# Two pair steps in four SwiGLU layers: the sums for a pair made one step earlier on VectorE

## The chip, the cores and the metric

One NeuronCore of a Trainium2 chip runs the whole program. The metric is device time in microseconds (us): the median of three runs of the kernel before is 1792.37 us.

## The reference

Two transformer blocks follow each other on 256 tokens of width 1024, in float32. The first has a mixer of four branches and a mixture of experts with SwiGLU experts. The second has two layers, each with a SwiGLU feed-forward network (FFN) ahead of its mixer and one behind it: four FFNs in all, called `ffn0` to `ffn3` in the kernel. The change touches these alone. Of the reference this matters:

```python
D_FF = 2816
def second_block(x, norm_gains, ffn_w_gate, ffn_w_up, ffn_w_down, ...):
    for layer in range(DEPTH_2):
        ...
        f = swiglu(rms_norm_2(x, g[0]), ffn_w_gate[layer, 0], ffn_w_up[layer, 0], ffn_w_down[layer, 0])
        x = x + 0.5 * rms_norm_2(f, g[1])
        ...
        f = swiglu(rms_norm_2(x, g[4]), ffn_w_gate[layer, 1], ffn_w_up[layer, 1], ffn_w_down[layer, 1])
        x = x + 0.5 * rms_norm_2(f, g[5])
```

`swiglu(h, g, u, d)` is `(silu(h @ g) * (h @ u)) @ d`.

## The kernel before

**Steps and units.** An FFN runs in 11 steps (s = 0 to 10) of 256 hidden columns each. The weights come from HBM as units of 128 x 2048 float32 (1 MB), which SyncE loads in order into `ring`, a ring of 5 places. A place is loaded anew when the unit in it has been split (or, for the first two units of a pair, when TensorE is done with what was made of it). Step s uses two gate/up units, 3s-1 and 3s, and one down unit, 3s+4.

**Splits.** TensorE multiplies in a float32 form of reduced precision, so each operand is a high part and a low part, and each product is three matmuls. ScalarE copies a unit's high part (`split` at L994) into a slot of `w_a` or `w_b`, of which there are four, as soon as TensorE has used the unit that was in the slot; VectorE then subtracts it for the low part (`split` at L1718). Both engines take the units in order: three splits to a step.

**A plain step on TensorE.** `gate_up(s, 0)` (24 matmuls into bank 4, token half 0), `turn(s-1)` (four transposes of the hidden values), `gate_up(s, 1)` (24 matmuls into bank 5), then the down product of the step before (`down_tile(s-1, 0)` and `(s-1, 1)`, 24 matmuls, L3449 to L3451). Ahead of the down product `down_ready(s-1)` waits for the semaphore `hid_done`.

**What the others do for it.** ScalarE makes `silu` (L1391) of each half; VectorE multiplies it with the other half (`hid_made`, L2336); after the turn ScalarE copies the high part (`hid_in`, L1431) and VectorE makes the low part (`hid_left`, L2343), which raises `hid_done`.

**Pairs.** `PAIRS = (3, 7)`: steps 3 and 4, and steps 7 and 8, are done together by Winograd's form of Strassen's product, with seven block products (`product`, L3483 to L3485) in the place of eight. For that VectorE makes sums of the inputs once for each FFN (`x_whole` L2351, `x_sums` L2357 to L2362, low parts in `x_left` L2392), and for each pair sums of the weight units b11, b21, b12, b22 in place in the ring: t1 (L2371), t3 (L2373), t2 (L2378), t4 (L2380), and the low part of t2 (`ring_left`, L2385). ScalarE makes the high parts of the input sums (`x_sums_high`, L1395) and of t2 (`pair_ahead`, L1401). The second product of a pair (m6) waits for `sum_ready("t2_lo_i")`, the low part of t2.

**The order.** Each engine runs its own program in order; the orders are written out by hand in the loops of `gated`. VectorE counts all these sums in one semaphore, `ffn_dve`, whose values follow the list `FFN_DVE`. On VectorE the input sums are spread over step 1 (`x_whole` after `hid_left`, `x_sums` between the last two splits, `x_left` at the end). The weight sums are in step 2 (and step 6 for the second pair): t1 and t3 after `hid_left`, t2, t4 and t2's low part after the second `hid_made`.

Of the kernel before, what the change touches and what calls it, by code (L numbers as in the profile page):

```python
# [8 lines left out]
ACT = mybir.ActivationFunctionType  # L9
ALU = mybir.AluOpType  # L10
# [13 lines left out]
RING = 5  # L24
# [28 lines left out]
PAIRS = (3, 7)  # L53
# [217 lines left out]
def build(nc, x, gains, stream, small_1, cmp_w1, small_2, consts, slots, out):  # L271
# [3 lines left out]
    with ExitStack() as ctx:  # L275
# [393 lines left out]

        FFNS = ["ffn0", "ffn1", "ffn2", "ffn3"]  # L670
        PAIR_DVE = ["t1", "t3", "t2", "t4", "t2_lo", "u2", "t4_lo", "u3", "c21", "t1_lo", "w", "c12", "c22"]
        FFN_DVE = ["x_raw", "s1", "s2", "s3", "s4", "s_lo"] + [f"{step}_{i}" for i in range(len(PAIRS)) for step in PAIR_DVE]
        FFN_ACT = ["s_hi"] + [f"{step}_{i}" for i in range(len(PAIRS)) for step in ("t2_hi", "m1", "t4_hi", "t1_hi")]
        FFN_PE = [f"{step}_{i}" for i in range(len(PAIRS)) for step in ("m6", "m7", "m4", "m5")]

# [281 lines left out]
        def _(act):  # L957
# [414 lines left out]
            def gated(name):  # L1372

                last = STEPS[name] - 1

                def split_at(n):
                    at = in_order(name, n)
                    if at is not None:
                        split(*at)

                def silu(s, t):
                    if s == 0:
                        act.wait_ge(S("rn"), 2 * NB[name] + t + 1)
                    if t == 0:
                        act.wait_ge(S("gu_0"), tops_done(name, s))
                    else:
                        act.wait_ge(S("unit_used"), D_UNITS[name] + place_A(name, s) + 2)
                    silu_of(bank[4 + t], t)

                def silu_of(src, t):  # L1390
                    act.activation(sil[:, t, :], src[:, 0:UC], ACT.Silu, scale=rn[:, t:t + 1]).then_inc(S("silu"), 1)  # L1391

                def x_sums_high():
                    act.wait_ge(S("ffn_dve"), ffn_at(FFN_DVE, name, "s4"))
                    act.activation(xs_hi[:, :, :, :], x_sum, ACT.Copy).then_inc(S("ffn_act"), 1)  # L1395

                def pair_ahead(i, s):
                    if i:
                        act.wait_ge(S("ffn_pe"), ffn_at(FFN_PE, name, f"m5_{i - 1}"))
                    act.wait_ge(S("ffn_dve"), ffn_at(FFN_DVE, name, f"t2_{i}"))  # L1400
                    act.activation(sum_hi[:, :], ring[:, pair_units(name, s)[0] % RING, :], ACT.Copy).then_inc(S("ffn_act"), 1)  # L1401

                def pair(i, s):
                    b11, b21, _, _ = pair_units(name, s)
                    act.wait_ge(S("unit_used"), b11 + 1)
                    act.activation(m_1, bank[4][:, :], ACT.Copy).then_inc(S("ffn_act"), 1)
                    hid_in(s - 1, range(0, 2))
                    split_at(3 * s + 3)
                    act.wait_ge(S("ffn_dve"), ffn_at(FFN_DVE, name, f"t4_{i}"))
                    act.wait_ge(S("ffn_pe"), ffn_at(FFN_PE, name, f"m6_{i}"))  # L1410
                    act.activation(sum_hi[:, :], ring[:, b21 % RING, :], ACT.Copy).then_inc(S("ffn_act"), 1)
                    act.wait_ge(S("unit_used"), b21 + 1)
                    silu_of(bank[4], 0)
                    split_at(3 * s + 4)
                    act.wait_ge(S("ffn_pe"), ffn_at(FFN_PE, name, f"m4_{i}"))
                    act.activation(sum_hi[:, :], w_sum, ACT.Copy).then_inc(S("ffn_act"), 1)
                    act.wait_ge(S("ffn_dve"), ffn_at(FFN_DVE, name, f"c21_{i}"))
                    silu_of(c_21, 1)
                    split_at(3 * s + 5)
                    hid_in(s, range(0, 2))  # L1420
                    split_at(3 * s + 6)
                    for t, c in enumerate((c_12, c_22)):
                        act.wait_ge(S("ffn_dve"), ffn_at(FFN_DVE, name, f"c{t + 1}2_{i}"))
                        silu_of(c, t)
                    split_at(3 * s + 7)
                    split_at(3 * s + 8)

                def hid_in(s, ts):
                    act.wait_ge(S("hid_turned"), TURN0[name] + s + ts.start + 1)
                    tok = slice(P * ts.start, P * ts.stop)  # L1430
                    act.activation(hid_2[:, s % 2, :, 0, tok], tiles(bank[6][:, :], 2)[:, :, tok], ACT.Copy).then_inc(S("hid_hi"), 1)  # L1431

                silu(0, 0)
                split(name, 3)
                split_at(4)
                silu(0, 1)
                split_at(5)
                for s in range(1, last):
                    if s in PAIRS:
                        pair(PAIRS.index(s), s)  # L1440
                    if s in PAIRS or s - 1 in PAIRS:
                        continue
                    silu(s, 0)
                    hid_in(s - 1, range(0, 2))
                    split_at(3 * s + 3)
                    silu(s, 1)
                    if s + 1 in PAIRS:
                        pair_ahead(PAIRS.index(s + 1), s + 1)
                    split_at(3 * s + 4)
                    split_at(3 * s + 5)  # L1450
                    if s + 2 == PAIRS[0]:
                        x_sums_high()
                silu(last, 0)
                hid_in(last - 1, range(0, 2))
                split_at(3 * last + 3)
                silu(last, 1)
                hid_in(last, range(0, 1))
                split_at(3 * last + 4)
                if name == "ffn2":
                    split("c", 0)  # L1460
                hid_in(last, range(1, 2))
# [243 lines left out]
        def _(dve):  # L1705
# [619 lines left out]
            def gated(name):  # L2325
# [20 lines left out]
                def own(step):  # L2346
                    dve.wait_ge(S("ffn_dve"), ffn_at(FFN_DVE, name, step))

                def x_whole():
                    dve.wait_ge(S("h_lo"), HI0[name] + 4)  # L2350
                    dve.tensor_tensor(x_raw, h_hi[:, :, :].bitcast(FP32), h_lo[:, :, :].bitcast(FP32), ALU.add).then_inc(S("ffn_dve"), 1)  # L2351

                def x_sums():
                    own("x_raw")
                    a11, a12, a21 = x_raw[:, 0:4, 0:P], x_raw[:, 4:8, 0:P], x_raw[:, 0:4, P:T]
                    a22 = x_raw[:, 4:8, P:T]
# [7 lines left out]
                def weight_sums(i, s):  # L2364
                    b11, b21, b12, b22 = pair_units(name, s)
                    raw = [ring[:, b % RING, :] for b in (b11, b21, b12, b22)]
                    if i:
                        dve.wait_ge(S("ffn_pe"), ffn_at(FFN_PE, name, f"m5_{i - 1}"))
                    dve.wait_ge(S(f"unit{b11 % RING}"), 16 * (b11 // RING + 1))
                    dve.wait_ge(S(f"unit{b12 % RING}"), 16 * (b12 // RING + 1))  # L2370
                    dve.tensor_tensor(w_sum, raw[2], raw[0], ALU.subtract).then_inc(S("ffn_dve"), 1)  # L2371
                    dve.wait_ge(S(f"unit{b22 % RING}"), 16 * (b22 // RING + 1))
                    dve.tensor_tensor(raw[2], raw[3], raw[2], ALU.subtract).then_inc(S("ffn_dve"), 1)  # L2373

                def more_weight_sums(i, s):
                    b11, b21, b12, _ = pair_units(name, s)
                    own(f"t3_{i}")
                    dve.tensor_tensor(ring[:, b11 % RING, :], ring[:, b12 % RING, :], ring[:, b11 % RING, :], ALU.add).then_inc(S("ffn_dve"), 1)  # L2378
                    own(f"t2_{i}")
                    dve.tensor_tensor(ring[:, b21 % RING, :], ring[:, b21 % RING, :], ring[:, b11 % RING, :], ALU.subtract)\  # L2380
                       .then_inc(S("ffn_dve"), 1)
# [51 lines left out]
                for s in range(1, last):  # L2433
                    if s in PAIRS:
                        pair(PAIRS.index(s), s)
                    if s in PAIRS or s - 1 in PAIRS:
                        continue
                    ahead = PAIRS.index(s + 1) if s + 1 in PAIRS else None
                    hid_made(s, 0)
                    hid_left(s - 1, range(0, 2))  # L2440
                    if s + 2 == PAIRS[0]:
                        x_whole()
                    if ahead is not None:
                        weight_sums(ahead, s + 1)
                    split_at(3 * s + 3)
                    hid_made(s, 1)
                    if ahead is not None:
                        more_weight_sums(ahead, s + 1)
                        ring_left(f"t2_hi_{ahead}", pair_units(name, s + 1)[0])
                    split_at(3 * s + 4)  # L2450
                    if s + 2 == PAIRS[0]:
                        x_sums()
                    split_at(3 * s + 5)
                    if s + 2 == PAIRS[0]:
                        x_left()
                hid_made(last, 0)
                hid_left(last - 1, range(0, 2))
                split_at(3 * last + 3)
# [1585 lines left out]
```

## Time and profile before

| | |
|---|---|
| median of 3 runs | 1792.37 us (1790.9 to 1793.34) |
| the profiled execution: its own time | 1793.34 us |
| its span in the profile | 1790.4 us |
| TensorE matmuls busy | 1754.3 us, 98% of the span |
| VectorE busy | 1389.7 us, 78% |
| ScalarE busy | 995.0 us, 56% |
| mean granted TensorE clock | 0.998 |

The profile is of one execution. The span runs from the first to the last recorded instruction, and the own time is some 3 us longer. Matmuls are pipelined and the ends of their records are modelled: in the FFNs one of 128x512 is recorded with 0.39 us, but they start 0.227 us apart. So the starts are what to read on TensorE. On VectorE, too, an instruction can start 0.08 us before the end that is recorded for the one before.

### The profile page before, as it was taken

How to read it: one execution, taken by the hardware profiler on the slowest of the kernel's cores; microseconds unless marked ns; L12 is line 12 of the kernel's file. 1: busy time of each engine (PE TensorE's matmuls, PEld its weight loads, DVE VectorE, ACT ScalarE, POOL GpSimd, SP SyncE). 2: the span in 40 equal slices, each digit the busy share in tenths (PEclk: the TensorE clock that was granted, in tenths of full speed). 3: DMA queues.
4: the chain of work that ended last, by engine and by line, in shares of the span. 5: the costliest groups of instructions: out<-in, count | busy, mean ns of one | idle time of the engine just before them, and what ended most of it. 6: DMA issues, size and time to landing. Idle time of an engine off the chain costs nothing.

```text
span 1790.4 us, 25225 instructions
## 1 busy us (share of the span) xinstructions
PE 1754.3 (98%) x10314; PEld 1482.6 (83%) x10314; DVE 1389.7 (78%) x1646; ACT 995.0 (56%) x1206; POOL 58.1 (3%) x98
## 2 busy tenths in 40 slices
PE   9999999999999999999999999999999999999998
PEld 8998898888888887787898988778877878787877
DVE  5349877788898898978498779886897667879784
ACT  5446653577777676645452355555555456656453
POOL 0040000000000001000000000000100010010000
PEclk9999999999999999999999999999999999999999
DMA  9343344699899897373442016527443745234631
GB/s 383 118 165 136 119 148 149 240 359 351 337 351 354 334 372 293 123 280 139 190 152 108 27 53 230 225 83 312 180 170 136 305 143 187 72 141 150 273 147 76
DMA packets 51379, 363.01 MB, mean 203 GB/s; under 512 B 5697, under 2 KB 5825, under 8 KB 8642
## 3 DMA queue, kind: packets, MB, share of 16 engines
q1 hardware_dynamic: 50976, 359.24, 52.6%
q8 instruction: 82, 1.34, 0.3%
q10 hardware_dynamic: 290, 2.17, 0.3%
q14 instruction: 31, 0.25, 0.0%
HBM read 360.34 MB, written 1.05 MB: 202 GB/s over the span
## 4 chain that ended last, share of the span: by engine, by line
PE 79%; DVE 15%; ACT 3%; issue 1%; DMA 1%; POOL 0%; DVEq 0%; POOLq 0%; ACTq 0%
PE bank L2866 8%; PE bank L3424 4%; PE bank L3426 4%; PE bank L3425 4%; PE bank L3451 3%; PE bank L3449 3%; PE bank L3450 3%; PE bank L3278 3%; PE bank L3280 3%; PE bank L3279 3%; DVE w_a L1718 3%; PE bank L3483 3%; PE bank L2924 3%; PE bank L3484 2%; PE bank L3485 2%; PE bank L3295 2%
## 5 line engine op out<-in xcount | busy, mean ns | idle before, releaser
L1718 DVE TENSOR_TENSOR w_a<-ring,w_a 128x2048 fp32r<-128x2048 f32 x220 | 500.4, 2287 | 132.5 <-ACT w_a L994 131.8
L994 ACT ACTIVATE w_a<-ring 128x2048 fp32r<-128x2048 f32 x219 | 416.2, 1913 | 121.4 <-PE bank L3451 42.1
L1718 DVE TENSOR_TENSOR w_b<-ring,w_b 128x2048 fp32r<-128x2048 f32 x63 | 144.1, 2287 | 29.3 <-ACT w_b L994 29.2
L994 ACT ACTIVATE w_b<-ring 128x2048 fp32r<-128x2048 f32 x63 | 120.5, 1912 | 36.2 <-PE bank L3426 17.8
L2866 PE MATMUL bank<-h,w_a 128*128 128x256 f32 x1040 | 137.3, 285 | 1.0 <-DVE ring_lo L1823 1.0
L2866 PEld LDWEIGHTS bank<-h,w_a 128*128 128x128 f32 x1040 | 128.8, 191 | 4.1 <-issue 3.0
L3449 PE MATMUL bank<-w_a,hid 128*128 128x512 f32 x280 | 109.9, 393 | 0.0
L3451 PE MATMUL bank<-w_a,hid 128*128 128x512 f32 x280 | 109.2, 390 | 0.0
L3450 PE MATMUL bank<-w_a,hid 128*128 128x512 f32 x280 | 109.0, 389 | 0.0
L3424 PE MATMUL bank<-w_a,h 128*128 128x512 f32 x240 | 95.0, 396 | 0.5 <-DVE w_a L1718 0.5
L3426 PE MATMUL bank<-w_a,h 128*128 128x512 f32 x240 | 93.7, 390 | 0.0
L3425 PE MATMUL bank<-w_a,h 128*128 128x512 f32 x240 | 93.4, 389 | 0.0
L1391 ACT ACTIVATE sil<-bank,tiny 128x256 f32<-128x256 f32 x64 | 30.4, 474 | 101.0 <-PE bank L3426 98.9
L3278 PE MATMUL bank<-w_a,xg 128*128 128x512 f32 x192 | 77.1, 402 | 0.0
L3280 PE MATMUL bank<-w_a,xg 128*128 128x512 f32 x192 | 75.0, 391 | 0.0
L3279 PE MATMUL bank<-w_a,xg 128*128 128x512 f32 x192 | 74.8, 390 | 0.0
L978 ACT ACTIVATE arena<-bank 128x512 f32<-128x512 f32 (+2 forms) x47 | 26.8, 571 | 74.8 <-PE bank L2866 54.8
L881 POOL TENSOR_SCALAR tiny<-tiny 128x1 f32<-128x1 f32 x20 | 10.7, 533 | 1588.7 <-ACT junk L1012 1002.4
L3451 PEld LDWEIGHTS bank<-w_a,hid 128*128 128x128 f32 x280 | 52.6, 188 | 11.2
L2336 DVE SCALAR_TENSOR_TENSOR hid<-bank,tiny,sil 128x256 f32<-128x256 f32 x64 | 30.7, 480 | 39.9 <-ACT sil L1391 39.9
L3450 PEld LDWEIGHTS bank<-w_a,hid 128*128 128x128 f32 x280 | 52.6, 188 | 10.9
L3449 PEld LDWEIGHTS bank<-w_a,hid 128*128 128x128 f32 x280 | 52.6, 188 | 10.8
(648 smaller groups left out, 4201.1 us busy)
## 6 DMA issues: line engine op xcount, KB each, us to landing
ring<-in_stream SPq DMA_DIRECT2D x330, 1024.0 KB, 5.3
G<-in_gains SPq DMA_DIRECT2D x14, 512.0 KB, 7.8
cmp_area<-in_cmp_w ACTq DMA_DIRECT2D x1, 2048.0 KB, 11.3
sm<-in_small SPq DMA_DIRECT2D x1, 1582.0 KB, 12.0
con<-in_consts SPq DMA_DIRECT2D x1, 1032.0 KB, 15.9
X<-in_x SPq DMA_DIRECT2D x2, 512.0 KB, 4.0
out_x<-X SPq DMA_DIRECT2D x4, 256.0 KB, 2.0
sm<-in_small SPq DMA_DIRECT2D x1, 730.5 KB, 22.5
```

The costliest lines, as they stand in the source:

```text
L994: act.activation(w_slot(unit)[:, 0, :], ring[:, unit % RING, :], ACT.Copy).then_inc(S("w_hi"), 1)
L1718: dve.tensor_tensor(w_slot(unit)[:, 1, :], ring[:, unit % RING, :], w_slot(unit)[:, 0, :].bitcast(FP32), ALU.subtract).then_inc(S("w_lo"), 1)
L2866: ins = pe.matmul(ps, w(wp, k), xp[:, k, :], start=(a == 0 and k == 0), stop=(a == 2 and k == terms - 1))
L3278: pe.matmul(bank[4][:, :], x_hi, w[0][:, k, :], start=(half == 0 and k == 0), stop=False)
L3279: pe.matmul(bank[4][:, :], x_hi, w[1][:, k, :], start=False, stop=False)
L3280: ins = pe.matmul(bank[4][:, :], x_lo, w[0][:, k, :], start=False, stop=(half == 1 and k == 3))
L3424: pe.matmul(bank[4 + t][:, :], x_hi, w[0][:, k, :], start=first, stop=False)
L3425: pe.matmul(bank[4 + t][:, :], x_hi, w[1][:, k, :], start=False, stop=False)
L3426: ins = pe.matmul(bank[4 + t][:, :], x_lo, w[0][:, k, :], start=False, stop=end)
L3449: pe.matmul(ps, x_hi, w[0][:, f, d], start=(s == 0 and f == 0), stop=False)
L3450: pe.matmul(ps, x_hi, w[1][:, f, d], start=False, stop=False)
L3451: return pe.matmul(ps, x_lo, w[0][:, f, d], start=False, stop=(s == last and f == 1))
```

## The change

VectorE makes all input sums (`x_sums`, which now holds `x_whole`'s addition) and three of the weight sums (t1, t3 and now also t2) at the end of the step that is two ahead of the pair (step 1 for the first pair, step 5 for the second), behind that step's last split. In the step just ahead of the pair it makes the low parts of the input sums after `hid_left`, t4 between the first split and the second `hid_made` (`last_weight_sum`), and t2's low part where it was. ScalarE makes the high parts of the input sums and of t2 (`pair_ahead`) after `hid_in` in the step just ahead of the pair, in front of that step's first split, where before the one was at the end of step 1 and the other behind the second `silu`. `FFN_DVE` follows the new order. The number of instructions and TensorE's program are the same.

```diff
-        FFN_DVE = ["x_raw", "s1", "s2", "s3", "s4", "s_lo"] + [f"{step}_{i}" for i in range(len(PAIRS)) for step in PAIR_DVE]
+        FFN_DVE = ["x_raw", "s1", "s2", "s3", "s4"] + [f"{step}_0" for step in PAIR_DVE[:3]] + ["s_lo"] + [f"{step}_0" for step in PAIR_DVE[3:]] \
+            + [f"{step}_{i}" for i in range(1, len(PAIRS)) for step in PAIR_DVE]
...
@@ ScalarE @@
-                def x_sums_high():
-                    act.wait_ge(S("ffn_dve"), ffn_at(FFN_DVE, name, "s4"))
-                    act.activation(xs_hi[:, :, :, :], x_sum, ACT.Copy).then_inc(S("ffn_act"), 1)
-
                 def pair_ahead(i, s):
-                    if i:
+                    if i == 0:
+                        act.wait_ge(S("ffn_dve"), ffn_at(FFN_DVE, name, "s4"))
+                        act.activation(xs_hi[:, :, :, :], x_sum, ACT.Copy).then_inc(S("ffn_act"), 1)
+                    else:
                         act.wait_ge(S("ffn_pe"), ffn_at(FFN_PE, name, f"m5_{i - 1}"))
                     act.wait_ge(S("ffn_dve"), ffn_at(FFN_DVE, name, f"t2_{i}"))
...
                     hid_in(s - 1, range(0, 2))
+                    if s + 1 in PAIRS:
+                        pair_ahead(PAIRS.index(s + 1), s + 1)
                     split_at(3 * s + 3)
                     silu(s, 1)
-                    if s + 1 in PAIRS:
-                        pair_ahead(PAIRS.index(s + 1), s + 1)
                     split_at(3 * s + 4)
                     split_at(3 * s + 5)
-                    if s + 2 == PAIRS[0]:
-                        x_sums_high()
...
@@ VectorE @@
-                def x_whole():
-                    dve.wait_ge(S("h_lo"), HI0[name] + 4)
+                def x_sums():
                     dve.tensor_tensor(x_raw, h_hi[:, :, :].bitcast(FP32), h_lo[:, :, :].bitcast(FP32), ALU.add).then_inc(S("ffn_dve"), 1)
-
-                def x_sums():
                     own("x_raw")
...
-                    dve.wait_ge(S(f"unit{b11 % RING}"), 16 * (b11 // RING + 1))
                     dve.wait_ge(S(f"unit{b12 % RING}"), 16 * (b12 // RING + 1))
                     dve.tensor_tensor(w_sum, raw[2], raw[0], ALU.subtract).then_inc(S("ffn_dve"), 1)
                     dve.wait_ge(S(f"unit{b22 % RING}"), 16 * (b22 // RING + 1))
                     dve.tensor_tensor(raw[2], raw[3], raw[2], ALU.subtract).then_inc(S("ffn_dve"), 1)
-
-                def more_weight_sums(i, s):
-                    b11, b21, b12, _ = pair_units(name, s)
                     own(f"t3_{i}")
-                    dve.tensor_tensor(ring[:, b11 % RING, :], ring[:, b12 % RING, :], ring[:, b11 % RING, :], ALU.add).then_inc(S("ffn_dve"), 1)
+                    dve.tensor_tensor(raw[0], raw[2], raw[0], ALU.add).then_inc(S("ffn_dve"), 1)
+
+                def last_weight_sum(i, s):
+                    b11, b21, _, _ = pair_units(name, s)
                     own(f"t2_{i}")
...
-                    ahead = PAIRS.index(s + 1) if s + 1 in PAIRS else None
                     hid_made(s, 0)
                     hid_left(s - 1, range(0, 2))
-                    if s + 2 == PAIRS[0]:
-                        x_whole()
-                    if ahead is not None:
-                        weight_sums(ahead, s + 1)
+                    if s + 1 == PAIRS[0]:
+                        x_left()
                     split_at(3 * s + 3)
+                    if s + 1 in PAIRS:
+                        last_weight_sum(PAIRS.index(s + 1), s + 1)
                     hid_made(s, 1)
-                    if ahead is not None:
-                        more_weight_sums(ahead, s + 1)
-                        ring_left(f"t2_hi_{ahead}", pair_units(name, s + 1)[0])
+                    if s + 1 in PAIRS:
+                        ring_left(f"t2_hi_{PAIRS.index(s + 1)}", pair_units(name, s + 1)[0])
                     split_at(3 * s + 4)
-                    if s + 2 == PAIRS[0]:
-                        x_sums()
                     split_at(3 * s + 5)
-                    if s + 2 == PAIRS[0]:
-                        x_left()
+                    if s + 2 in PAIRS:
+                        if s + 2 == PAIRS[0]:
+                            x_sums()
+                        weight_sums(PAIRS.index(s + 2), s + 2)
```

## Rows read from the trace of the kernel before

**Rows 1.** The page, part 1: busy us, share, instructions of each engine

```profile
PE 1754.3 (98%) x10314; PEld 1482.6 (83%) x10314; DVE 1389.7 (78%) x1646; ACT 995.0 (56%) x1206; POOL 58.1 (3%) x98
```

**Rows 2.** Waits of TensorE, whole span: us in total, times, longest

```profile
PE bank L3483 <- DVE ring_lo L2385: 9.6, 8, 1.4
```

**Rows 3.** Timeline, VectorE, ffn0 steps 1 and 2: start us, duration us, instruction, idle before

```profile
726.17 2.28 DVE L2351 TENSOR_TENSOR sm<-h 128x2048 f32<-128x2048 f32 x1
728.81 2.29 DVE L1718 TENSOR_TENSOR w_b<-ring,w_b 128x2048 fp32r<-128x2048 f32 x1 [0.36 <-ACT w_b L994]
...
734.04 0.68 DVE L2357 TENSOR_TENSOR H<-sm 128x512 f32<-128x512 f32 x1
...
736.98 2.29 DVE L1718 TENSOR_TENSOR w_a<-ring,w_a 128x2048 fp32r<-128x2048 f32 x1 [0.32 <-ACT w_a L994]
739.18 2.28 DVE L2392 TENSOR_TENSOR f_hi<-H,xs_hi 128x2048 fp32r<-128x2048 f32 x1
741.39 0.48 DVE L2336 SCALAR_TENSOR_TENSOR hid<-bank,tiny,sil 128x256 f32<-128x256 f32 x1
741.78 0.68 DVE L2343 TENSOR_TENSOR hid<-bank,hid 128x512 fp32r<-128x512 f32 x1
742.38 2.28 DVE L2371 TENSOR_TENSOR F<-ring 128x2048 f32<-128x2048 f32 x1
...
749.38 2.28 DVE L2378 TENSOR_TENSOR ring<-ring 128x2048 f32<-128x2048 f32 x1
751.69 2.29 DVE L2380 TENSOR_TENSOR ring<-ring 128x2048 f32<-128x2048 f32 x1
753.90 2.29 DVE L2385 TENSOR_TENSOR ring_lo<-ring,sum_hi 128x2048 fp32r<-128x2048 f32 x1
```

**Rows 4.** Timeline, ScalarE, ffn0 step 2

```profile
743.65 1.92 ACT L994 ACTIVATE w_a<-ring 128x2048 fp32r<-128x2048 f32 x1 [2.21 <-PE bank L3426]
...
751.69 1.92 ACT L1401 ACTIVATE sum_hi<-ring 128x2048 fp32r<-128x2048 f32 x1 [4.91 <-DVE ring L2378]
753.51 1.90 ACT L994 ACTIVATE w_b<-ring 128x2048 fp32r<-128x2048 f32 x1
```

**Rows 5.** Timeline, TensorE, ffn0: down product of step 1, turn, product m6

```profile
746.11 0.39 PE L3449 MATMUL bank<-w_a,hid 128*128 128x512 f32 x1
...
754.27 0.60 PE L3440 MATMUL bank<-con,hid 128*128 128x128 f32 x4
756.24 0.50 PE L3483 MATMUL bank<-sum_hi,xs_hi 128*128 128x512 f32 x1 [1.37 <-DVE ring_lo L2385]
```

**Rows 6.** DMA issues from 725 to 745 us: count, KB, us to landing

```profile
ring<-in_stream SPq DMA_DIRECT2D x3, 1024.0 KB, 4.8
```

**Rows 7.** Timeline, VectorE and TensorE, ffn0 steps 5 and 6

```profile
803.53 2.29 DVE L1718 TENSOR_TENSOR w_a<-ring,w_a 128x2048 fp32r<-128x2048 f32 x1 [2.84 <-ACT w_a L994]
...
812.67 0.39 PE L3449 MATMUL bank<-w_a,hid 128*128 128x512 f32 x1
...
820.16 2.28 DVE L2385 TENSOR_TENSOR ring_lo<-ring,sum_hi 128x2048 fp32r<-128x2048 f32 x1
```

**Rows 8.** Timeline, VectorE, ffn3: last split of step 1, low part of t2

```profile
1631.19 2.29 DVE L1718 TENSOR_TENSOR w_a<-ring,w_a 128x2048 fp32r<-128x2048 f32 x1 [0.31 <-ACT w_a L994]
...
1648.12 2.29 DVE L2385 TENSOR_TENSOR ring_lo<-ring,sum_hi 128x2048 fp32r<-128x2048 f32 x1
```

**Rows 9.** Timeline, TensorE, after ffn2

```profile
1447.42 1.69 PE L2881 MATMUL bank<-con,F 128*128 128x128 f32 x8 [1.79 <-DVE F L1759]
1448.85 0.77 PE L3875 MATMUL bank<-w_a,h 128*128 128x512 f32 x1
...
1451.82 0.40 PE L3876 MATMUL bank<-w_a,h 128*128 128x512 f32 x1
```

**Rows 10.** Windows after ffn2: length; busy PE, PEld, DVE, ACT, POOL; clock; DMA

```profile
1450.00:1451.00 1.00, 1.00 (x4) 0.81 (x3) 0.92 (x3) 1.00 (x3) 0.00 (x0) 0.50 0.00 0
```

## The prediction

> **What bounds the kernel now.** I read the shares of the engines first, then what TensorE waited for, then the timelines of VectorE, ScalarE and TensorE around a pair. TensorE has matmuls in flight for 98% of the span [rows 1], so time is gained or lost only where TensorE's starts move. In the FFNs its largest wait is the one that the change is about: the first matmul of m6, behind the low part of t2, 8 times (4 FFNs, 2 pairs each), 9.6 us in all [rows 2]. That is the most a better order of the sums can give back.
>
> The timelines show why VectorE is late there. In `ffn0` step 2 it runs without a pause from 736.98 to the end of t2's low part at 753.90 + 2.28 = 756.18 [rows 3], and m6 starts at 756.24, after 1.37 us of idle time [rows 5]. In step 1 VectorE does have pauses, and the kernel before fills them: `x_whole` runs from 726.17, in front of a split that had to wait for ScalarE anyway and lost only 0.36 us more, and the four small sums run from 734.04 up to 0.32 us before the last split, which again waits for ScalarE [rows 3]. Those splits come when they do because ScalarE waits for TensorE to free a slot, not because of VectorE.
>
> **What moves, and what stands behind it.** No instruction is added or removed. What matters is what is queued behind each moved one on its own engine. Two consecutive 128x2048 operations of VectorE start 2.20 us apart, or 2.31 us where the second reads the first (736.98 to 739.18, and 749.38 to 751.69 [rows 3]).
>
> *First pair, VectorE.* Up to the last split of step 1 (start 736.98, still set by TensorE and ScalarE) nothing comes sooner; the two pauses are just left empty. Behind it now stand: the input addition, from 739.18, 2.31; the four small sums, 2.54 (from 734.04 to 736.66 less the 0.08 of overlap [rows 3]); t1 2.20; t3 2.31 (t2 reads it); t2 2.20. That is 11.56 us, so `hid_made(2, 0)` starts at 750.74 and not at 741.39. `hid_left(1)` follows 0.39 later and takes 0.68 [rows 3], so it ends at 751.81 and not at 742.46. TensorE waits for just that: `down_ready(1)`. Its down product of step 1 started at 746.11 [rows 5] and had 3.6 us to spare. It now starts at about 751.86, a new stall of 5.75 us.
>
> *First pair, ScalarE.* The high part of t2 now stands in front of the first split of step 2. It starts 0.03 after t2 ends (749.38 + 2.28 against 751.69 [rows 3, 4]); t2 now ends at 750.82, so it starts at 750.85, the split 1.82 later (753.51 - 751.69 [rows 4]) at 752.67, and that ends at 754.59, where before it started at 743.65. Behind it wait the second `silu` of step 2 and two more splits. VectorE, which did the input sums' low part meanwhile (751.73 to 754.01), gets to its split at 754.61, t4 at 756.81, `hid_made(2, 1)` at 759.01, and t2's low part at 759.40: 5.50 us later than 753.90 [rows 3].
>
> *Does TensorE feel all of that?* After the stall it has 36 matmuls (down product and first block product) and the turn. Before, the 36 took 754.27 - 746.11 = 8.16 us, 0.227 each [rows 5]. With 0.11 for the restart (the first matmul behind a wait is recorded with 0.50, not 0.39 [rows 5]) it ends the turn at 751.86 + 0.11 + 8.16 + 0.60 = 760.7. It then still waits for t2's low part, to 761.74. So the old wait does not go: some 1.0 us of it is left, and the stall of 5.75 comes on top. m6 starts at 761.74 against 756.24: **5.5 us** lost. After m6 both engines go on in the old order with the same distance between them, and as TensorE has next to no idle time in which to catch up, the loss stays.
>
> *Second pair.* There are no input sums here. The last split of step 5 starts at 803.53 [rows 7]. Behind it t1 starts at 805.73, t3 at 807.93, t2 at 810.24, `hid_made(6, 0)` at 812.44, and `hid_left(5)` ends at 812.83 + 0.68 = 813.51; the down product had started at 812.67 [rows 7], so it stalls for 0.9 us. t2 ends at 812.52, the high part starts at 812.55, ScalarE's split at 814.37, ending at 816.29; VectorE idles from 813.5 to 816.32, then split, t4 (818.52), `hid_made` (820.72), low part at 821.11 against 820.16 [rows 7]: **0.95 us** lost.
>
> *The other FFNs.* From the last split of step 1 to t2's low part it is 16.92 us in `ffn0` and 16.93 in `ffn3` [rows 3, 8]; `ffn1` and `ffn2` and the four second pairs repeat the pattern. So the sum is 4 x (5.5 + 0.95) = 25.8 us.
>
> *Loads.* t3 now needs its unit (b22) a step sooner. That unit is loaded when the split before the last has ended. For the first pair this is at 734.1, and it lands 4.8 us later [rows 3, 6], 7 us ahead of t3 at 746.2. For the second pair the split before the last ended 2.84 us ahead of 803.53 [rows 7], so the unit lands at about 805.5 and t3 starts at 807.9. I cost it at nothing; without that cover a late unit would push t3 and all behind it one for one.
>
> *The clock.* After `ffn2` TensorE was idle for 1.79 us and then did only eight transposes [rows 9]; the granted clock then was 0.50, the lower level of 1.2 GHz [rows 10]. The next seven matmuls took 1451.82 - 1448.85 = 2.97 us, where at 0.227 each they take 1.59: 1.4 us lost. The waits of 1.4 us in the pairs brought no fall that the 0.998 of the whole run would have room for. A new stall of 5.75 us is far longer than the one that was enough, so I expect a fall in each of the four first pairs (not in the second ones, with 0.9 us). TensorE has about 1.0 us to spare ahead of m6, so of 1.4 us only 0.4 counts: 1.6 us for four. Bounds: no fall costs 0; if all 36 matmuls ran at the lower level (0.43 each, 2.97 / 7) it would be 36 x 0.2 - 1.0 = 6.2 us each, 25 in all. I take the value of the row, as no stretch of before at the lower level is longer than that, and one twice as long (2.8 - 1.0 = 1.8 each, 7.2 in all) for the upper side.
>
> The Trainium skill bears on this (TensorE: Matmul & The Clock Gate, "Why this matters for your kernels"): long idle gaps between bursts of matmuls throw the array back to half rate. By that rule each of the four long stalls brings a fall, and the sum is 27.4; by the row of m6's 1.37 us alone, which brought none, it would be 25.8.
>
> **The sum.** 25.8 + 1.6 = 27.4 us. On the profiled execution's own time: 1793.34 + 27.4 = 1820.7 us. The median of the three runs is 1.0 below that execution, so for the median I predict 1792.37 + 27.4 = **1819.8 us**, 1.5% slower.
>
> **The rivals.** A difference of 0.2% (3.6 us) is about what a measurement of this kernel can tell from none.
>
> *A, faster: the sums are out of step 2's way and the wait is gone.* t2's low part is ready before m6, nothing else becomes late, and all 9.6 us come back: 1782.8 us. This turns on one point: `hid_left` has to end by 746.1. Between the last split's successor (739.18) and that there are 6.9 us, 1.1 of them for `hid_made` and `hid_left`, so it decides for itself at 5.8 us of sums; there are 11.56. It could come only if an engine did a later ready instruction ahead of a queued one. The trace speaks against it: VectorE idled 2.84 us in front of the split at 803.53 [rows 7] and 0.36 in front of 728.81 [rows 3] with ready work behind. The Trainium skill (TensorE: Matmul & The Clock Gate, Part 1, on queue depths) calls the queues of ScalarE and VectorE strictly first in, first out; by it A gives nothing, and without it -9.6 us. Chance 0.04.
>
> *B, no change.* The low parts come no sooner, and the down product's wait is covered by something I overlook: 1792.4. For it speaks only that 11.56 us of sums move by less than the 16 us of a step. Chance 0.02.
>
> *C, the clock does not fall.* 1792.37 + 25.8 = 1818.2. Chance 0.12.
>
> *D, the clock stays low for about twice as long.* 25.8 + 7.2: 1825.4. Chance 0.14.
>
> *E, the second pairs lose nothing* because part of their 0.95 us is covered: 4 x 5.5 + 1.6 = 23.6, so 1816.0. Their margin is thin enough for that. Chance 0.08.
>
> **How the numbers follow.** The forecast itself has 0.60. C, D and E all end within 1816.0 and 1825.4; with some room for durations that differ by a tenth of a us over 8 pairs and a long chain, the range is 1812 to 1829. Outside lie A, B and the far end of the clock's bound, less than 0.1. Slower by over 0.2%: 0.94; within it: 0.02; faster: 0.04.
>
> **What would show it.** TensorE's waits should have a new row, the first matmul of the down product (L3449) behind the `hid` of `hid_left`: 8 times, 5.7 at the longest, about 26 us in all; and m6's row should still be there, some 1 us each in the second pairs, and between nothing and 1 us in the first, by how much the clock eats of it. VectorE should have idle time of some 2.8 us ahead of the first split of step 6, behind ScalarE, and again in front of the two last splits of step 1. The granted clock should be below 1.00 in each first pair's stretch. The prediction is wrong if L3449 does not wait (then A), if its wait is there but m6's is gone or much longer, or if the loss is not the same in all four FFNs.

## The result and the profile after

The changed kernel takes 1820.44 us (median of 4 runs, 1819.04 to 1822.6) against 1792.16 us (4 runs): a ratio of 1.0158, 95% interval 1.0141 to 1.0177. That is 28.3 us slower; 27.4 and a median of 1819.8 us were forecast. The profiled execution took 1819.23 us, with a span of 1817.4.

What TensorE waited for, over the whole span (total us, times, longest); this answers to [rows 2]:

```profile
PE bank L3441 <- DVE hid L2341: 25.5, 8, 5.6
PE bank L3475 <- DVE ring_lo L2379: 4.1, 4, 1.0
```

L3441 is the first matmul of the down product and L2341 is `hid_left`; neither line had a row of its own before. L3475 is m6: of its eight waits (9.6 us) four are left. So 25.5 us of new waits stand against 5.5 us that went.

VectorE in `ffn0`, the end of step 1 and step 2 (start us, duration us, instruction, idle time before), against [rows 3]:

```profile
729.00 2.29 DVE L1716 TENSOR_TENSOR w_b<-ring,w_b 128x2048 fp32r<-128x2048 f32 x1 [2.55 <-ACT w_b L995]
...
737.15 2.29 DVE L1716 TENSOR_TENSOR w_a<-ring,w_a 128x2048 fp32r<-128x2048 f32 x1 [2.85 <-ACT w_a L995]
739.36 2.28 DVE L2348 TENSOR_TENSOR sm<-h 128x2048 f32<-128x2048 f32 x1
...
748.74 2.29 DVE L2369 TENSOR_TENSOR ring<-ring 128x2048 f32<-128x2048 f32 x1
750.95 0.48 DVE L2334 SCALAR_TENSOR_TENSOR hid<-bank,tiny,sil 128x256 f32<-128x256 f32 x1
751.35 0.68 DVE L2341 TENSOR_TENSOR hid<-bank,hid 128x512 fp32r<-128x512 f32 x1
...
754.81 2.29 DVE L1716 TENSOR_TENSOR w_a<-ring,w_a 128x2048 fp32r<-128x2048 f32 x1 [0.59 <-ACT w_a L995]
757.02 2.29 DVE L2374 TENSOR_TENSOR ring<-ring 128x2048 f32<-128x2048 f32 x1
759.23 0.48 DVE L2334 SCALAR_TENSOR_TENSOR hid<-bank,tiny,sil 128x256 f32<-128x256 f32 x1
759.62 2.28 DVE L2379 TENSOR_TENSOR ring_lo<-ring,sum_hi 128x2048 fp32r<-128x2048 f32 x1
```

The last split of step 1 starts where it did, to 0.2 us; the pauses of 2.55 and 2.85 us in front of two splits of step 1 are what the input sums had filled. From 739.36 on the moved sums take 11.59 us, and `hid_left` ends at 752.03.

TensorE in the same place, against [rows 5]:

```profile
752.08 0.80 PE L3441 MATMUL bank<-w_a,hid 128*128 128x512 f32 x1 [5.60 <-DVE hid L2341]
752.67 0.63 PE L3442 MATMUL bank<-w_a,hid 128*128 128x512 f32 x1
...
755.19 0.39 PE L3442 MATMUL bank<-w_a,hid 128*128 128x512 f32 x1
...
761.77 0.60 PE L3432 MATMUL bank<-con,hid 128*128 128x128 f32 x4
762.12 0.47 PE L3475 MATMUL bank<-sum_hi,xs_hi 128*128 128x512 f32 x1
```

The first seven matmuls behind the stall take 3.11 us where 1.59 would do (7 x 0.227), and m6 no longer waits: TensorE comes to it 0.2 us after t2's low part. The granted clock of that stretch (window, its length, busy us of PE, PEld, DVE, ACT, POOL, then the clock):

```profile
752.00:754.00 2.00, 1.92 (x5) 1.54 (x6) 2.00 (x2) 2.00 (x2) 0.00 (x0) 0.50 0.00 0
754.00:756.00 2.00, 2.00 (x8) 1.63 (x7) 1.41 (x2) 2.00 (x3) 0.00 (x0) 0.72 0.00 0
756.00:758.00 2.00, 2.00 (x11) 1.65 (x10) 2.00 (x2) 0.95 (x1) 0.00 (x0) 1.00 0.00 0
```

The second pair in `ffn0`, VectorE and TensorE, against [rows 7]:

```profile
809.32 2.29 DVE L1716 TENSOR_TENSOR w_a<-ring,w_a 128x2048 fp32r<-128x2048 f32 x1 [2.84 <-ACT w_a L995]
...
822.18 2.29 DVE L1716 TENSOR_TENSOR w_a<-ring,w_a 128x2048 fp32r<-128x2048 f32 x1 [2.85 <-ACT w_a L995]
...
819.38 0.50 PE L3441 MATMUL bank<-w_a,hid 128*128 128x512 f32 x1 [0.77 <-DVE hid L2341]
...
829.32 0.50 PE L3475 MATMUL bank<-sum_hi,xs_hi 128*128 128x512 f32 x1 [1.02 <-DVE ring_lo L2379]
```

### The profile page after: what moved, and what is told of

It reads as the page before. It is cut to its first block, busy times and chain, and to the rows that moved or that the text cites. A ratio compares the mean times of both kernels' runs of the same rounds, so it can differ in the third digit from the quotient of the medians.

```text
span 1817.4 us, 25221 instructions
## 1 busy us (share of the span) xinstructions
PE 1761.6 (97%) x10314; PEld 1486.6 (82%) x10314; DVE 1390.4 (77%) x1646; ACT 996.4 (55%) x1206; POOL 58.2 (3%) x98
## 4 chain that ended last, share of the span: by engine, by line
PE 82%; DVE 13%; ACT 3%; issue 1%; DMA 1%; POOL 0%; DVEq 0%; POOLq 0%; ACTq 0%
PE bank L2858 8%; PE bank L3441 4%; PE bank L3416 4%; PE bank L3418 4%; PE bank L3417 4%; PE bank L3442 4%; PE bank L3443 4%; PE bank L3270 3%; PE bank L3272 3%; PE bank L3271 3%; PE bank L3475 3%; PE bank L3476 3%; PE bank L3477 3%; PE bank L2916 2%; DVE w_a L1716 2%; PE bank L3287 2%
## 5 line engine op out<-in xcount | busy, mean ns | idle before, releaser
L3441 PE MATMUL bank<-w_a,hid 128*128 128x512 f32 x280 | 112.8, 403 | 19.1 <-DVE hid L2341 19.1
L3442 PE MATMUL bank<-w_a,hid 128*128 128x512 f32 x280 | 111.0, 397 | 0.0
L3443 PE MATMUL bank<-w_a,hid 128*128 128x512 f32 x280 | 110.8, 396 | 0.0
L3441 PEld LDWEIGHTS bank<-w_a,hid 128*128 128x128 f32 x280 | 53.9, 192 | 32.8 <-DVE hid L2341 21.7
L3443 PEld LDWEIGHTS bank<-w_a,hid 128*128 128x128 f32 x280 | 53.7, 192 | 11.7
L3442 PEld LDWEIGHTS bank<-w_a,hid 128*128 128x128 f32 x280 | 53.9, 193 | 11.0
L1352 ACT ACTIVATE sil_m<-bank,tiny 128x256 f32<-128x256 f32 x40 | 19.0, 475 | 71.4 <-PE bank L3272 71.4
```

The source lines that it names most:

```text
L3441: pe.matmul(ps, x_hi, w[0][:, f, d], start=(s == 0 and f == 0), stop=False)
L3442: pe.matmul(ps, x_hi, w[1][:, f, d], start=False, stop=False)
L3443: return pe.matmul(ps, x_lo, w[0][:, f, d], start=False, stop=(s == last and f == 1))
```

## Experiments

All times are medians beside runs of the kernel before on the same chip. Where a run stands against the changed kernel, that is across chips, with 1820.44 for it.

### ScalarE's order put back

```diff
@@ ScalarE, step s, on the changed kernel @@
                     hid_in(s - 1, range(0, 2))
-                    if s + 1 in PAIRS:
-                        pair_ahead(PAIRS.index(s + 1), s + 1)
+                    if s + 1 == PAIRS[0]:
+                        x_sums_high()
                     split_at(3 * s + 3)
                     silu(s, 1)
+                    if s + 1 in PAIRS:
+                        pair_ahead(PAIRS.index(s + 1), s + 1)
```

> The changed kernel with ScalarE's order put back in step s ahead of a pair: high part of the input sums after hid_in, then the first split, the second silu, and only then the high part of t2. VectorE's order stays that of the change. Theory Q (the loss comes from hid_left queued on VectorE behind the moved sums; ScalarE's order costs only what VectorE idles behind it): the down product still stalls 5.6 us in each first pair and 0.8 in each second; in the second pairs VectorE no longer idles 2.85 us ahead of its split, t2's low part ends about 2.9 us sooner and m6's wait of 1.0 us is gone; in the first pairs VectorE gains 0.66 us, but TensorE, slowed by the clock, reaches m6 at that same moment, so nothing. Sum 4 x 1.05 = 4.2 us less than the changed kernel: about 1816. Rival R (ScalarE's late split is what makes the change slow): most of the 28 us comes back, 1795 to 1800.

Measured: 1817.43 us (before 1792.57; ratio 1.0138, 1.0118 to 1.0157), 3.0 us less than the changed kernel. The down product waits as before:

```profile
PE bank L3444 <- DVE hid L2344: 25.4, 8, 5.6
```

Among the waits there is no row for m6 any more: in the second pairs the distance from the first matmul of the down product to m6 fell from 9.94 to 8.66 us.

```profile
820.10 0.50 PE L3444 MATMUL bank<-w_a,hid 128*128 128x512 f32 x1 [0.74 <-DVE hid L2344]
...
828.76 0.47 PE L3478 MATMUL bank<-sum_hi,xs_hi 128*128 128x512 f32 x1
```

So ScalarE's new place costs 1.3 us in each second pair, 5.1 in all, and the rest of the loss isn't its. In the first pairs nothing is won: the four distances sum to 42.1 us here and to 42.0 in the changed kernel. That the time fell by 3.0 us and not by 5.1 is in part the clock elsewhere: in this run's profiled execution it fell after `ffn2`, at the place of [rows 9], and in that of the changed kernel it did not, which is about 1.4 us.

### Input sums put back

```diff
@@ VectorE, on the changed kernel @@
                     hid_left(s - 1, range(0, 2))
+                    if s + 2 == PAIRS[0]:
+                        x_whole()
                     if s + 1 == PAIRS[0]:
                         x_left()
...
                     split_at(3 * s + 4)
+                    if s + 2 == PAIRS[0]:
+                        x_sums()
                     split_at(3 * s + 5)
                     if s + 2 in PAIRS:
-                        if s + 2 == PAIRS[0]:
-                            x_sums()
                         weight_sums(PAIRS.index(s + 2), s + 2)
```

ScalarE's high part of the input sums went back to the end of step 1 with them.

> The changed kernel with the input sums back where they were: the addition and the four small sums on VectorE in the pauses of step 1, their high part on ScalarE at the end of step 1. The weight sums t1, t3, t2 stay a step early, ScalarE's high part of t2 stays ahead of the split. Theory Q: behind the last split there are now 6.7 us and not 11.56, hid_left(1) ends 4.85 us sooner, the down product stalls 0.9 us and not 5.6, the clock doesn't fall, m6 starts 0.67 us later than in the kernel before. Sum over the kernel before 4 x (0.67 + 0.95) = 6.5 us: about 1798.7. Rival R (ScalarE's order is what costs): this leaves it as it is for t2, so the loss stays over 20 us, 1812 or more. Rival W (the weight sums themselves, moved a step early, are what costs): the same, 1812 or more.

Measured: 1798.69 us (before 1792.57; 1.0034, 1.0022 to 1.0046). TensorE's waits:

```profile
PE bank L3483 <- DVE ring_lo L2385: 8.1, 8, 1.0
PE bank L3449 <- DVE hid L2344: 6.0, 8, 0.8
```

The stall of the first pairs is down from 5.6 us to 0.8. Some 22 of the 28 us came from the 4.85 us of input sums that in each FFN had been taken out of pauses and put in front of `hid_left`; both rivals (ScalarE's order, the weight sums) are out as the main cause.

### The input addition alone put back

Of the edit above only `x_whole` (the 128x2048 addition); the four small sums stay behind the last split.

```diff
@@ VectorE, on the changed kernel @@
                     hid_left(s - 1, range(0, 2))
+                    if s + 2 == PAIRS[0]:
+                        x_whole()
                     if s + 1 == PAIRS[0]:
                         x_left()
```

> The changed kernel with the input addition alone (one 128x2048 operation) back in its pause in step 1. Theory Q: behind the last split there are 9.25 us, so the down product stalls 3.4 us in each first pair; t2's low part starts 3.2 us later than in the kernel before. If the stall of 3.4 us doesn't bring the clock down: 4 x (3.2 + 0.95) = 16.6 us over the kernel before, 1808.8. If it does: 0.5 more for each, 1810.8, and the granted clock of the 8 us behind each stall is well under 1. Rival R: no difference from the changed kernel, 1820.

Measured: 1811.41 us (before 1792.57; 1.0106, 1.0085 to 1.0126), so the case with the clock. TensorE behind the stall:

```profile
750.05 0.50 PE L3446 MATMUL bank<-w_a,hid 128*128 128x512 f32 x1 [3.29 <-DVE hid L2341]
750.38 0.40 PE L3447 MATMUL bank<-w_a,hid 128*128 128x512 f32 x1
...
751.66 0.63 PE L3446 MATMUL bank<-w_a,hid 128*128 128x512 f32 x1
752.09 0.63 PE L3447 MATMUL bank<-w_a,hid 128*128 128x512 f32 x1
```

and the granted clock:

```profile
750.00:752.00 2.00, 1.95 (x7) 1.64 (x8) 2.00 (x1) 2.00 (x2) 0.00 (x0) 0.85 0.00 0
752.00:754.00 2.00, 2.00 (x6) 1.52 (x5) 1.41 (x2) 2.00 (x3) 0.00 (x0) 0.50 0.00 0
```

The stall follows the length of the moved block: 11.6 us of sums stall the down product 5.6 us, 9.25 stall it 3.3, 6.7 stall it 0.8. In `ffn0`, shown here, the matmuls resume at the full clock, and it falls only over a us later. In the other three FFNs they resume at half the clock behind the same 3.29 us, and 13, 6 and 12 of them run slow.

### Both put back

Input sums as in the kernel before and ScalarE's `pair_ahead` behind the second `silu`: what is left of the change is t1, t3 and t2 a step early, `x_left` behind `hid_left`, and t4 ahead of the second `hid_made`.

```diff
@@ ScalarE, on the kernel with the input sums put back @@
-                    if s + 1 in PAIRS:
-                        pair_ahead(PAIRS.index(s + 1), s + 1)
                     split_at(3 * s + 3)
                     silu(s, 1)
+                    if s + 1 in PAIRS:
+                        pair_ahead(PAIRS.index(s + 1), s + 1)
```

> Input sums back in their pauses and ScalarE's order that of the kernel before; all that is left of the change is t1, t3 and t2 behind the last split of the step two ahead of the pair, and x_left and t4 where the change has them. Theory Q: in the first pair the down product stalls 0.9 us, and m6 starts as in the kernel before, because VectorE works without a pause up to t2's low part in any order; in the second pair the stall of 0.9 us takes the place of m6's wait of 1.06. Sum 0, within 1 us of the kernel before: 1791 to 1793. Rival W (moving the weight sums early costs by itself): over 1796. Rival A (moving them early gains the 9.6 us): 1783 to 1786.

Measured: 1790.68 us (12 runs; before 1792.32; 0.999, 0.9982 to 0.9999). The waits of m6 are down to 1.2 us in all (four of 0.3), and those of the down product stand in their place:

```profile
PE bank L3449 <- DVE hid L2344: 6.0, 8, 0.8
```

From where the down product would start to m6 it is 10.13 and 9.83 us in the kernel before (first and second pair); here about 0.9 of stall with 9.20 and 8.66. So the wait changed its place and some 0.3 us per FFN is won. Moving all three weight sums early neither pays nor costs much by itself.

### The sums behind `hid_left`

The moved block (`x_sums`, t1, t3, t2), whole, behind `hid_left` in the step ahead of the pair.

```diff
@@ VectorE, on the changed kernel @@
                     hid_left(s - 1, range(0, 2))
                     if s + 1 == PAIRS[0]:
+                        x_sums()
+                    if s + 1 in PAIRS:
+                        weight_sums(PAIRS.index(s + 1), s + 1)
+                    if s + 1 == PAIRS[0]:
                         x_left()
...
-                    if s + 2 in PAIRS:
-                        if s + 2 == PAIRS[0]:
-                            x_sums()
-                        weight_sums(PAIRS.index(s + 2), s + 2)
```

> The changed kernel with the same block of sums in the same order, but behind hid_left in the step ahead of the pair, and so not a step early; ScalarE as changed. Theory Q (each engine works off its queue in order, and TensorE's two deadlines are hid_left for the down product and t2's low part for m6): the down product doesn't stall at all, and everything falls on m6. t2's low part starts 8.7 us later than in the kernel before in each first pair and 3.9 in each second, so 4 x 12.6 = 50 us, and about 1.5 us for the clock behind each of the four waits of some 10 us: 1848. If it is only hid_left's place that made the change slow, and the lateness of the sums matters no more than before: near the kernel before, 1792 to 1800.

Measured: 1857.78 us (before 1792.02; 1.0374, 1.0357 to 1.0392), 65.8 us slower. The down product has no wait, and:

```profile
PE bank L3432 <- DVE hid L2334: 45.1, 8, 8.0
PE bank L3475 <- DVE ring_lo L2379: 8.7, 8, 1.1
```

L3432 is `turn(s)`, which comes just ahead of m6 and needs the second `hid_made`, and that is queued behind the sums as well. From the down product to m6 it is 18.54 and 13.77 us, 8.4 and 3.9 more than before, so 49 us as expected. Most of the other 16 is the clock: its mean is 0.980, and it falls in the second pairs too. The product that starts 19.9 us behind m6 in the kernel before starts 21.5 to 22.1 us behind it here, 14.7 us over the eight pairs. I had priced that at 6 us, with the length of the low stretches in the kernel before.

### A filler in the stall

On the kernel of the first experiment, in TensorE's step just ahead of the first pair; what it multiplies is the identity, into a bank that nothing reads:

```diff
                     gate_up(s, 1)
+                    if s + 1 == PAIRS[0]:
+                        keep_busy(48, 7)
                     if s < last:
                         down_ready(s - 1, range(0, 2))
```

> e1_scalar_order_back with 48 matmuls of 128x128 (identity by identity, into bank 7, which nothing reads) ahead of the down product of the step before the first pair, some 4.8 us that lie in the stall. They add nothing to the result. If the fall of the clock in the stall is what makes TensorE late at m6: the clock stays up, the 36 matmuls take 8.2 us and not 9.7, m6 starts when t2's low part is ready, 0.9 us sooner than in e1 in each first pair, 3.5 us in all: about 1812.5. If the clock plays no part, or these short matmuls don't hold it: the same time as e1, about 1816, with a granted clock under 1 behind each stall.

Measured: 1829.45 us (before 1792.57; 1.0204, 1.0185 to 1.0223). This missed, as the filler was mispriced: each product is two matmul records of float32, and it took 10.64 us, 5 longer than the stall. The time alone says nothing on the price of the clock, but the trace does. The down products start 4.9 us later behind `hid_left`, 19.4 in all. From down product to m6, at full clock and with t2's low part ready in time, it is 8.64 us in all four FFNs against 10.84, 10.28, 10.55 and 10.38 in the first experiment, 7.5 less in all. The difference, 11.9 us, is what the run lost on the first experiment (12.0). For a filler that fits the stall the run was made again with 24.

```diff
-                        keep_busy(48, 7)
+                        keep_busy(24, 7)
```

> e5_filler_in_stall with 24 of the filler's products and not 48. There each product ran as two matmul records and the 96 took 10.64 us, 5 us longer than the stall; 48 take 5.3 us, a little less than it. If the fall of the clock is what makes TensorE late at m6: the granted clock stays at 1.00 behind the stall, the 36 matmuls take 8.2 us, m6 waits for t2's low part again, and starts 0.9 us sooner than in e1 in each first pair: 3.5 us less than e1, about 1814. If it plays no part: 1817.4, as e1.

Measured: 1810.38 us (before 1792.02; 1.0103, 1.0086 to 1.012), 7.0 us less than without the filler. TensorE:

```profile
746.90 5.52 PE L2949 MATMUL bank<-con 128*128 128x128 f32 x48
752.66 0.50 PE L3444 MATMUL bank<-w_a,hid 128*128 128x512 f32 x1 [0.24 <-DVE hid L2344]
...
761.86 0.50 PE L3478 MATMUL bank<-sum_hi,xs_hi 128*128 128x512 f32 x1 [0.30 <-DVE ring_lo L2382]
```

The stretch behind the filler runs at full clock:

```profile
752.00:754.00 2.00, 1.76 (x10) 1.35 (x10) 2.00 (x3) 2.00 (x2) 0.00 (x0) 1.00 0.00 0
```

From down product to m6 it is 9.20 us in all four FFNs, against 10.84, 10.28, 10.55 and 10.38 without the filler: 5.2 us in sum. The other 1.8 lie within the interval of the two ratios; in the profiled executions 1.4 us of difference come from the fall after `ffn2`, which is there without the filler and not with it. So the clock costs 1.3 us a stall here, where m6 then waits 0.3 us for t2's low part, and 1.9 with the longer filler, where nothing holds m6.

### t1 and t3 of the second pair alone

```diff
@@ VectorE, on the kernel before @@
-                    if ahead is not None:
+                    if ahead == 0:
                         weight_sums(ahead, s + 1)
...
                     if s + 2 == PAIRS[0]:
                         x_left()
+                    if s + 2 == PAIRS[1]:
+                        weight_sums(1, s + 2)
```

> The kernel before, with one thing moved: t1 and t3 of the second pair (not t2, not the first pair) behind the last split of step 5. Theory Q: 4.4 us of sums fit ahead of hid_left, which ends 1.5 us before the down product needs it; VectorE is then ahead by what it idled in step 5, t2's low part ends before m6 could start, and the wait of 1.0 us at the four second pairs goes. 4.2 us faster than the kernel before: 1788. If that work only shifts the wait to a later product of the pair: no difference, 1792.

Measured: 1789.32 us (12 runs; before 1792.32; 0.9981, 0.9972 to 0.9989), 3.0 us faster. No row for the down product, and m6:

```profile
PE bank L3485 <- DVE ring_lo L2385: 6.2, 8, 1.4
```

The second pairs' share is 0.2 us each, not nothing, because VectorE now idles in front of the next split:

```profile
811.17 0.68 DVE L2343 TENSOR_TENSOR hid<-bank,hid 128x512 fp32r<-128x512 f32 x1
812.79 2.29 DVE L1718 TENSOR_TENSOR w_a<-ring,w_a 128x2048 fp32r<-128x2048 f32 x1 [0.94 <-ACT w_a L994]
```

### And the first pair

In addition t1 of the first pair ahead of the last split of step 1, and the second `hid_made` between t2 and t4 in both pairs. `FFN_DVE` follows the order. What each of these two moves gives by itself was not measured.

```diff
@@ VectorE, on the kernel of the experiment above @@
                     if s + 2 == PAIRS[0]:
                         x_sums()
+                        weight_sums(0, s + 2, t1_only=True)
                     split_at(3 * s + 5)
...
-                        weight_sums(ahead, s + 1)
+                        weight_sums(ahead, s + 1, t1_done=True)
...
-                    hid_made(s, 1)
+                    if ahead is None:
+                        hid_made(s, 1)
...
+                    hid_made(s - 1, 1)
                     own(f"t2_{i}")
```

> As e4_t1_t3_second_pair, and for the first pair t1 moved ahead of the last split of step 1 (filling the 0.32 us pause there) and the second hid_made put between t2 and t4 (so that t4 doesn't follow at once on the sum that it reads, 0.1 us). In the first pairs VectorE is the limit, so all that is left is pauses: 0.43 us each, 1.7 us in all. 5.9 us faster than the kernel before: 1786.3. If VectorE isn't the limit in the first pairs, the same as e4: 1788.

Measured: 1785.65 us (6 runs; before 1792.32; 0.9962, 0.9948 to 0.9976), 6.7 us faster: it beats both kernels. Down product to m6 is 9.60 us in the first pairs (10.12 before) and 8.83 in the second (9.81), 4 x 1.5 = 6.0 us, and of m6's waits four of 0.8 are left:

```profile
PE bank L3491 <- DVE ring_lo L2389: 3.3, 4, 0.8
```

## Why the prediction was right, and where it was off

- **The splits of step 1 don't come sooner.** Shown: the last one starts at 737.15 (736.98 before).
- **The block of sums.** 11.56 us against 11.59; `hid_left` ends at 752.03 against 751.81, 0.2 of it the later start. Cause, not only place: three block lengths gave three stalls as computed.
- **The new stall of the down product.** 5.75 against 5.6 us recorded idle in the first pairs, 0.9 against 0.77 in the second.
- **ScalarE's queue.** VectorE's 2.85 us of idle time in step 6 is there, and putting the order back took the wait away in the second pairs; the first pairs were held by the clock instead, as expected.
- **m6's delay in the first pairs.** From last split to m6 it is 24.97 us in `ffn0` (19.26 before), so 5.7 us, and in the four FFNs 5.7, 6.8, 6.1 and 6.1; 5.5 + 0.4 for the clock was forecast. The term that was too small is the clock: behind equal stalls the low stretch differs from FFN to FFN, and the 36 matmuls took 9.69, 10.79, 10.03 and 10.04 us, where they take 8.30 behind the filler of 24 at full clock: 1.4 to 2.5 us lost, and not the one value of 1.4. In `ffn1` twelve matmuls ran slow. About 2.5 us of it counted, not 1.6. The prediction had named a loss that isn't the same in all four FFNs as a sign of being wrong; that sign is there, and this term is why.
- **The second pairs.** 0.95 forecast, 1.03 measured (20.00 us against 18.97 from last split to m6).
- **The sum, and some luck in it.** From last split to m6 the eight pairs lost 28.8 us in all, but the profiled spans differ by 27.0. Most of the difference is a fall of the clock that the prediction took for fixed: after `ffn2` TensorE has the same gap and the same eight transposes as in [rows 9], yet in the changed kernel's execution the clock stays up (granted clock 1.00 from 1468 to 1472 us), and the next seven matmuls take 1.69 us and not 2.97. So part of what the pairs lost beyond the forecast came back by chance. How often this fall comes in the executions without a profile isn't shown.

```profile
1468.79 1.32 PE L2873 MATMUL bank<-con,F 128*128 128x128 f32 x8 [1.79 <-DVE F L1757]
1470.23 0.47 PE L3867 MATMUL bank<-w_a,h 128*128 128x512 f32 x1
...
1471.92 0.39 PE L3868 MATMUL bank<-w_a,h 128*128 128x512 f32 x1
```

- **The loads.** No wait of VectorE for a transfer appeared in front of t1 or t3.
- **What the profile would show.** One detail was wrong: the pauses in step 1 open in front of its first and its last split, not of the last two. It enters no sum.
- **Rival A** (all 9.6 us back) named its own point, 5.8 us of sums. 6.7 us stalled the down product by 0.8, and 4.4 us didn't stall it; so the point is right and the change was on the wrong side of it. Rivals B, C and E are out: the time is not that of before, the clock fell in all four first pairs, and the second pairs lost 1.03 us each. D, low stretches twice as long, was near the truth in `ffn1` alone.

The Trainium skill's rule (TensorE: Matmul & The Clock Gate, "Why this matters for your kernels") that long idle gaps cost the full clock agrees with the four stalls of 5.6 us and the four of 3.3, and the filler shows that it is TensorE's idleness that does it. Its statement in Part 1 that VectorE and ScalarE work off their queues in strict order agrees with these traces: in step 1 of the changed kernel VectorE idled 2.55 and 2.85 us in front of two splits, with the input addition, which the kernel before ran in that step from 726.17 on, queued behind them.

## What to carry over

Work that is moved ahead in an in-order queue is put in front of something, so the budget for it is the slack of the next thing another engine waits for, here 5.8 us ahead of `hid_left`, and not the length of the step. Look first at which pauses the work fills where it is: sums that had cost nothing there cost over 5 us in each FFN when they were gathered into one block. Where the slack is kept (4.4 us of sums, one pause filled), the same idea gives 6.7 us.

## What was not expected of the hardware

In one of four stalls of 3.3 us TensorE's matmuls resumed at full clock for about 1.2 us before it fell to half, so the loss need not start with the first matmul behind the stall. Equal stalls in one run were followed by low stretches of 7 to 12 matmuls (5.6 us of stall) and of 6 to 13 (3.3 us) at 0.43 us in the place of 0.227, so over this span the longer stall did not bring the longer stretch. The gap of 1.79 us after `ffn2` brought the fall in one execution and not in another. A float32 matmul of 128x128 that was priced from ten records at 0.1 us was two records of 0.11 each.
